# The sample tile of an eight-core encoder layer: its projections as one piece for all channel groups, in place of four units

**Profiler page.** The page is one execution under the profiler, slowest core; times in us unless marked ns, Lnnn a source line. Parts: engine busy times, 40 slices in busy tenths (PEclk is TensorE's granted clock), DMA queues, the critical chain, the costliest instruction groups (busy, mean ns, idle before and its releaser), DMA issues.

```text
span 670.0 us, 11095 instructions; the slowest of 8 cores (667.7 to 670.0 us)
## 1 busy us (share of the span) xinstructions
PE 628.5 (94%) x3208; PEld 295.5 (44%) x3208; DVE 337.5 (50%) x586; ACT 351.2 (52%) x590; POOL 267.8 (40%) x334
## 2 busy tenths in 40 slices
PE   1879869999999999999999999999999999999993
PEld 1334644444444444444444444444444444444441
DVE  2377555545444544455544554444444544454554
ACT  4466575545555554555455555555564444444452
POOL 2145433533364236533364325433553326422442
PEclk9999889999999999999999999999999999999998
DMA  8996992734455433545444445633343333232122
GB/s 243 297 327 217 210 312 72 246 85 126 126 158 126 125 89 97 150 123 125 88 149 127 126 126 127 157 105 89 106 127 59 85 78 88 80 110 66 64 94 94
DMA packets 73129, 90.43 MB, mean 135 GB/s; under 512 B 52704, under 2 KB 53728, under 8 KB 73072
## 3 DMA queue, kind: packets, MB, share of 16 engines
q1 hardware_dynamic: 22288, 75.31, 34.5%
q10 hardware_dynamic: 49632, 12.33, 11.5%
q0 software_dynamic: 1152, 2.10, 2.2%
HBM read 62.02 MB, written 17.48 MB: 119 GB/s over the span
## 4 chain that ended last, share of the span: by engine, by line
PE 84%; issue 4%; DVE 4%; DMA 3%; POOL 2%; ACT 2%; DVEq 0%; SPq 0%; POOLq 0%; ACTq 0%
PE PB L426 42%; PE PB L481 17%; PE PB L488 17%; PE PB L496 4%; DMA hbT<-hb 2%; PE PB L438 1%; DMA xn<-xp 1%; PE PB L470 1%; PE TR L445 1%; POOL sA L1127 1%; DVE tA L893 1%; POOL sB L1127 1%; ACT tA L680 0%; DVE tB L925 0%; POOL xo L1148 0%
## 5 line engine op out<-in xcount | busy, mean ns | idle before, releaser
L426 PE MATMUL PB<-hnT,winA 128*128 128x512 bf16 x992 | 225.9, 381 | 3.2 <-ACT winA L713 3.1
L1088 POOL TENSOR_TENSOR st<-st,nh 128x1 f32<-128x1 f32 x99 | 55.9, 564 | 252.9 <-DVE st L807 118.3
L426 PEld LDWEIGHTS PB<-hnT,winA 128*128 128x128 bf16 x992 | 96.8, 98 | 120.7 <-issue 6.9
L488 PE MATMUL PB<-wgb,hbT 128*128 128x512 bf16 x528 | 119.5, 379 | 2.5 <-DVE hbT L832 1.8
L481 PE MATMUL PB<-woutb,yT 128*128 128x512 bf16 x512 | 115.7, 379 | 1.2 <-DVE yT L944 1.2
L426 PE MATMUL PB<-hnT,winB 128*128 128x512 bf16 x512 | 115.7, 379 | 0.0
L1148 POOL TENSOR_TENSOR xo<-xo,th 128x1024 f32<-128x1024 f32 x32 | 75.3, 2353 | 28.3 <-DVE th L846 28.3
L488 PEld LDWEIGHTS PB<-wgb,hbT 128*128 128x128 bf16 x528 | 51.4, 98 | 65.3 <-issue 3.8
L839 DVE TENSOR_TENSOR xo<-PB,xo 128x512 f32<-128x512 f32 x66 | 45.6, 691 | 65.6 <-PE PB L481 65.6
L481 PEld LDWEIGHTS PB<-woutb,yT 128*128 128x128 bf16 x512 | 50.1, 98 | 61.5 <-issue 1.4
L426 PEld LDWEIGHTS PB<-hnT,winB 128*128 128x128 bf16 x512 | 49.8, 98 | 59.5
(11 more groups left out here) (127 smaller groups left out, 610.0 us busy)
## 6 DMA issues: line engine op xcount, KB each, us to landing
xn<-xp SPq DMA_DIRECT2D x32, 512.0 KB, 6.2
xo<-xp SPq DMA_DIRECT2D x32, 512.0 KB, 4.4
yp<-xo SPq DMA_DIRECT2D x31, 512.0 KB, 3.1
xo<-w_in SPq DMA_DIRECT2D x9, 512.0 KB, 10.6
pin<-ppT SPq DMA_DIRECT2D x8, 512.0 KB, 6.2
yT<-w_in SPq DMA_DIRECT2D x6, 512.0 KB, 10.5
woutb<-w_out POOLq DMA_DIRECT2D x8, 256.0 KB, 14.7
th<-w_in SPq DMA_DIRECT2D x3, 512.0 KB, 10.8
```

The lines of the kernel that those rows point to most:

```text
L426: mm = e.matmul(dst[:, 0:n], lhsT=wts[:, c, k, r * 128:(r + 1) * 128], rhs=src[:, k, 0:n], start=(k == 0), stop=(k == 7))
L488: mm = e.matmul(b[:, :], lhsT=hbT[:, k, :], rhs=wgb[:, k, hf * 512:(hf + 1) * 512], start=(k == 0), stop=(k == 7))
L1088: e.tensor_tensor(out=col, in0=col, in1=nh[:, :], op=ALU.pow).then_inc(done, 1)
```

**Old kernel.**

| | before |
|---|---|
| time, median of 3 runs | 672.17 us (670.23 to 672.32) |
| profiled execution, its own time | 671.75 us |
| its span, slowest core | 670.0 us (all cores 667.7 to 670.0) |
| TensorE (PE) busy | 628.5 us, 94% of the span |
| VectorE (DVE) / ScalarE (ACT) / GpSimd (POOL) busy | 50% / 52% / 40% |
| DMA, mean | 135 GB/s |
| 80 to 100 us of the span: PE busy, granted clock | 14.91 of 20 us, 0.84 |
| 140 to 160 us, a prompt tile | 20.00 of 20 us, 1.00 |

**Reference program.**

```
hn = rmsnorm(h, g_mix)
hA, bA, cA, zA, vB, zB = split(hn @ w_in)        # six sections of 512 channels
u = cA * hA;  c = depthwise width-3 conv(u) + bias;  yA = bA * c * silu(zA)
pooled = trailing mean of vB over 2/4/8/16 frames (by group of 128 channels) - vB
yB = (pooled_g @ pool_w_g) * pool_scale * silu(zB)
h = h + concat[yA, yB] @ w_out
h = h + (p @ w_ple) * sigmoid(rmsnorm(h, g_ple) @ w_ple_gate);  y = rmsnorm(h, g_final)
```

**Change tried.** The sample tile is no longer four units: the prompt tiles' units are numbered alone (32), and between units 3 and 4 stands one piece of work for the sample, in which each of the six sections is 32 matmuls of 128x128 for all four groups into one bank of 512 columns. Each section's work on the other engines is one instruction over 512 columns where the groups need no scalars of their own. The sample's pooling products stand within unit 4, and its buffers are laid out afresh. The next prompt tile's blocks (5 to 8) are transposed between the sections, their normalization and the gate conversions are placed anew (all eight conversions on VectorE), and the loads are reordered. The core of the diff:

```diff
+            def proj_s(sec):
+
+                b = take("S", sec)
+                if sec == 0:
+                    e.wait_ge(v_nT, S0 + 1)
+                for c in range(4):
+                    o = c if sec < 4 else gof(c)
+                    for k in range(8):
+                        if sec < 4:
+                            w = winA[:, c, k, sec * 128:(sec + 1) * 128]
+                        else:
+                            w = winB[:, c, k, (sec - 4) * 128:(sec - 3) * 128]
+                        mm = e.matmul(b[:, o * 128:(o + 1) * 128], lhsT=w, rhs=hnTS[:, k, :],
+                                      start=(k == 0), stop=(k == 7))
+                mm.then_inc(pe_s, 1)
+
+            def pool_mm_s():
+                e.wait_ge(v_spl, 4)
+                b = take("SM")
+                for g in range(4):
+                    mm = e.matmul(b[:, g * 128:(g + 1) * 128], lhsT=pwb[:, g, :], rhs=tB3[:, g * 128:(g + 1) * 128],
+                                  start=True, stop=True)
+                mm.then_inc(pe_sm, 1)
...
-                    if 4 <= n < 8:
-                        n_transposes(tr_at[n])
-                    proj(take("B", n, 0), winB, c, 0, src, T, pe_b)
-                    proj(take("B", n, 1), winB, c, 1, src, T, pe_b)
-                if 4 <= n < 8:
-                    pool_mm(n - 1)
+                    if n == 4:
+                        pool_mm_s()
+                    proj(take("B", n, 0), winB, c, 0, src, 512, pe_b)
+                    proj(take("B", n, 1), winB, c, 1, src, 512, pe_b)
                 if n <= NU and n in w_at and not o_by_dma(w_at[n]):
                     o_transposes(w_at[n])
+                if n == 3:
+                    n_transposes(5)
+                    proj_s(0)
+                    proj_s(1)
+                    n_transposes(6)
+                    pool_mm(3)
+                    for sec in (2, 3, 4):
+                        proj_s(sec)
+                    n_transposes(7)
+                    n_transposes(8)
+                    proj_s(5)
...
+            def u_copy_s():
+                e.wait_ge(g_cch, 2)
+                e.wait_ge(pe_s, 1)
+                e.activation(out=USA[:, :, 2:34], in_=streams(bank("S", 0)[:, :]), func=AF.Copy).then_inc(a_su, 1)
+
+            def conv0_s(c):
+                e.wait_ge(g_ya, 4)
+                e.wait_ge(v_su, 1)
+                e.activation(out=streams(tA3[:, :])[:, 4 * c:4 * c + 4, :], in_=USA[:, 4 * c:4 * c + 4, 0:32],
+                             func=AF.Identity, scale=cw(0, c), bias=cbias(c)).then_inc(a_sc, 1)
+
+            def silu_a_s():
+                e.wait_ge(pe_s, 3)
+                e.activation(out=tA2[:, :], in_=bank("S", 2)[:, :], func=AF.Silu).then_inc(a_sz, 1)
+
+            def v_copy_s():
+                e.wait_ge(g_cch, 2)
+                e.wait_ge(pe_s, 5)
+                e.activation(out=VSA[:, :, 16:48], in_=streams(bank("S", 4)[:, :]), func=AF.Copy).then_inc(a_sv, 1)
+
+            def silu_b_s():
+                e.wait_ge(v_m, 4)
+                e.wait_ge(pe_s, 6)
+                e.activation(out=tB1[:, :], in_=bank("S", 5)[:, :], func=AF.Silu).then_inc(a_szb, 1)
...
-            for n in range(4, NS_DONE):
-                u_copy(n)
-                square1(norm_at[n])
-                conv0(n)
-                silu_a(n)
-                v_copy(n)
-                scale1(norm_at[n])
-                if n >= 5:
-                    convert_gate(2 * (n - 5) + 1)
-                silu_b(n)
-            for n in range(NS_DONE, NU):
...
+            u_copy_s()
+            square1(7)
+            for c in range(4):
+                conv0_s(c)
+            scale1(7)
+            silu_a_s()
+            square1(8)
+            v_copy_s()
+            scale1(8)
+            square1(9)
+            silu_b_s()
+            scale1(9)
+            for n in range(4, NU):
...
+            def pooled_s():
+
+                V1, V0 = VSA[:, 4:8, :], VSA[:, 0:4, :]
+                a1 = sA[:, 384:520].rearrange("p (s t) -> p s t", s=4)
+                b1 = sB[:, 384:512].rearrange("p (s t) -> p s t", s=4)
+                a0 = sA[:, 384:512].rearrange("p (s t) -> p s t", s=4)
+                e.wait_ge(a_sv, 1)
+                e.wait_ge(v_pl, 4)
+                e.wait_ge(pe_m, 4)
+                e.tensor_tensor(out=a1, in0=V1[:, :, 14:48], in1=V1[:, :, 13:47], op=ALU.add).then_inc(v_ss, 1)
+                e.wait_ge(v_ss, 1)
+                e.tensor_tensor(out=b1, in0=a1[:, :, 2:34], in1=a1[:, :, 0:32], op=ALU.add).then_inc(v_ss, 1)
+                e.wait_ge(v_ss, 2)
+                e.tensor_tensor(out=a0, in0=V0[:, :, 16:48], in1=V0[:, :, 15:47], op=ALU.add).then_inc(v_ss, 1)
+                pool_out_s(1, b1)
+                e.wait_ge(v_ss, 3)
+                pool_out_s(0, a0)
+                for g in (3, 2):
+                    e.wait_ge(g_ss, 4 if g == 3 else 7)
+                    pool_out_s(g, sums_s(g)[1][:, :, 16:48])
+
+            def mix_b_s():
+                e.wait_ge(a_szb, 1)
+                e.wait_ge(pe_sm, 1)
+                for g in range(4):
+                    e.scalar_tensor_tensor(out=yTS[:, 4 + g, :], in0=bank("SM")[:, g * 128:(g + 1) * 128],
+                                           scalar=pscale(g), in1=tB1[:, g * 128:(g + 1) * 128], op0=ALU.mult,
+                                           op1=ALU.mult).then_inc(v_sm, 1)
...
-            for n in range(4, NS_DONE):
-                u_mul(n)
-                stat1(norm_at[n])
-                taps(n)
-                b_mul(n)
-                copy_hnT(tr_at[n])
-                pooled(n - 1)
-                if n >= 5:
-                    convert_gate(2 * (n - 5))
-                if gof(n) < 2:
-                    window_sum(n)
-                mix_b(n - 1)
-            for n in range(NS_DONE, NU):
+            copy_hnT(5)
+            pooled(3)
+            copy_hnT(6)
+            stat1(7)
+            u_mul_s()
+            for c in range(4):
+                taps_s(c)
+            mix_b(3)
+            b_mul_s()
+            stat1(8)
+            for k in (0, 1):
+                convert_gate(k)
+            copy_hnT(7)
+            copy_hnT(8)
+            stat1(9)
+            for k in (2, 3):
+                convert_gate(k)
+            for n in range(4, NU):
                 if n - 1 in w_at:
                     if not o_by_dma(w_at[n - 1]):
                         copy_hbT(w_at[n - 1])
                     stat2(w_at[n - 1])
-                if n == NS_DONE + 1:
-                    e.wait_ge(g_st, 8)
+                if n == 5:
+                    e.wait_ge(g_st, 2)
+                    e.wait_ge(v_spl, 4)
                     for k in (0, 1):
                         convert(("ple", k), wpb[:, k, :], 0.5)
                 u_mul(n)
-                pooled(n - 1)
+                if n == 4:
+                    pooled_s()
+                else:
+                    pooled(n - 1)
                 if n in tr_at and not n_by_dma(tr_at[n]):
                     copy_hnT(tr_at[n])
                 taps(n)
                 if n in g_at:
                     gate_ple(g_at[n])
-                mix_b(n - 1)
+                if n >= 5:
+                    mix_b(n - 1)
                 if n in norm_at:
                     stat1(norm_at[n])
                 b_mul(n)
-                if n == NS_DONE:
-                    convert_gate(6)
+                if n == 4:
+                    for k in (4, 5):
+                        convert_gate(k)
                 add_out(w_at[n])
+                if n == 4:
+                    for k in (6, 7):
+                        convert_gate(k)
+                    mix_b_s()
...
+            def sums_of_sample():
+                e.wait_ge(a_sv, 1)
+                e.wait_ge(v_pl, 4)
+                done = 0
+                for g in (3, 2):
+                    for s, (out, in0, in1) in enumerate(sums_s(g)[0]):
+                        if s > 0:
+                            e.wait_ge(g_ss, done)
+                        e.tensor_tensor(out=out, in0=in0, in1=in1, op=ALU.add).then_inc(g_ss, 1)
+                        done += 1
...
-            for n in range(NU):
+            e.tensor_copy(out=USA[:, :, 0:2], in_=cu).then_inc(g_cch, 1)
+            e.tensor_copy(out=VSA[:, :, 1:16], in_=cv).then_inc(g_cch, 1)
+            for n in range(4):
+                if n >= 1:
+                    v_hist(n - 1)
+                if n == 1:
+                    pow1(S0)
+                if n == 3:
+                    pow1(5)
+                mix_a(n)
+                if n == 3:
+                    pow1(6)
+                if n == 2:
+
+                    e.wait_ge(a_sq1, 4)
+                    e.wait_ge(a_hsq, 1)
+                    for k in range(8):
+                        e.dma_start(out=woutb[:, k, :], in_=w_out[k * 128:(k + 1) * 128, :]).then_inc(d_wo, 16)
+                if gof(n) >= 2:
+                    window_sum(n)
+            v_hist(3)
```

(119 more changed lines are left out.)

285 lines of the change are left out of this document (146 added, 139 removed).

**After the run.** The edit saved 1.3% of the run time.

The changed kernel takes 0.9874 of the time before (95% interval 0.986 to 0.9888): 662.12, 662.99 and 663.75 us against a median of 671.68 us, that is 663.2 us by the ratio, 8.5 us less.

What follows compares the result with a forecast made beforehand. TensorE, busy for 94% of the span, was taken as the bound; 9.1 + 1 less 3 less 0.5, about 6.6 us, with perhaps 1 or 2 from earlier pooling, gave about 7.5 us gain: 664.7 us, range 660.5 to 668.5.

Steps and rivals of the forecast that it cites:

- The waits that go: In the sample tile's four units, TensorE's waits of 2.37, 1.02, 1.74 and 2.31 us for VectorE's pooled tile go: 7.4 us.
- The slow clock: Next prompt tile's first 16 full matmuls save 1.7 us, the stretch after the first wait perhaps 1; new wait returns 0.5.
- The saving reaches the end: TensorE bounds every unit after the sample stage, so its saving there, up to 9.1 us, should reach the end.
- The new wait: Between scaling the next prompt tile's third and fourth blocks, ScalarE has 3.5 us of work; TensorE waits about 3 us.
- Earlier pooling of the last prompt unit: Pooling the last prompt unit before the sample earlier may add 1 or 2 us to the gain.
- The way to the other side: Eight gate conversions on VectorE, four before work TensorE needs; late loads stall TensorE, about 676 us; chance of slower 0.04.

**Why the prediction was right, and where its reasons were not.**

**Main cause.** The kernel became 8.5 us faster (ratio 0.9874) because TensorE, which bounds everything behind this stage, no longer stands still for the sample's pooled tiles and runs less of its work at the lower clock. On one core (core 3) the stage from the sample's first work to the end of the next prompt tile's first unit fell from 40.03 to 32.14 us: idle time 8.35 to 3.11 us, busy time for the same matmuls 31.68 to 29.03 us. All of the idle time before but 0.02 us is five waits that end on a pooled tile, and none of these is left. That such waits reach the end was shown by putting one back: with the pooling products right behind the sample's last section, all else of the change kept, TensorE waited 3.29 us for the pooled tile and, as a side effect of the edit, 3.30 us for the PSUM bank of its result, each with slow matmuls behind, and the kernel took 672.17 us, all of the gain gone. Which part of the change freed the pooled tiles, the one piece or the new order of the other engines' work, was not taken apart.

**The waits that go (7.4 us predicted).** Right. The four waits were 7.53 us on this core, and a fifth of 0.80 us for the last sample unit, left out of the sum, went too.

**The slow clock (about 2.7 us to go, 0.5 us to come back).** Right in direction, and near in its balance on core 3. There the stretches behind the first and the last wait before took 1.6 and 1.7 us longer than the same matmuls at full speed; the one behind the new wait takes 1.5 us longer (transposes and 32 short matmuls in 3.73 us, against 2.23 us on core 1). That is 1.8 us of the 2.65 us of busy time; the rest is not shown to be the clock. On five other cores nothing came back. Behind the last wait before, 16 full matmuls ran at a granted clock of 0.67 of 2.4 GHz and took 5.30 us; after the change the same 16 run at 1.00 and take 3.62 us. The Trainium skill ("TensorE: Matmul & The Clock Gate", Part 1: The HAM clock gate) has two levels, 1.2 and 2.4 GHz, the lower one after idleness. The trace agrees: the slow stretches behind waits have 0.55 to 0.72 in the mean, as a stay at the lower level and a return within the stretch would give.

**The saving reaches the end.** Right: on core 3 the stage is 7.89 us and the span 7.4 us shorter, and the time of the slowest core 8.5 us. In all nine kernels the stage on that core and the time move together within 2 us. And within one execution, that of the four sample units with all their edits, the four cores with a slow stretch behind the last wait had spans of 665.2 to 665.9 us, the four without one 662.5 to 663.8 us.

**The new wait (about 3 us predicted).** Size and place were right, 2.53 us in front of the transposes of the next tile's fourth block; the reason was wrong, so the size came out by luck. The prediction had it that ScalarE has two evictions and two norm passes, 3.5 us, between the scaling of the third and the fourth block. With only ScalarE's order changed, so that nothing stands between the two, the wait was still 2.52 us (and the kernel took 665.08 us, because the next block's norm then came late). The prediction also put all four normalizations of the next tile inside the sample's matmuls; the first block's was done ahead of them, and the second's but for its scaling. The chain of waits of the changed kernel shows what set the wait (start, duration, what):

```profile
78.55 0.14 DVE st L861
78.70 0.61 DVE pT L1001
79.34 0.05 issue
79.39 0.50 ACT tA L742
...
82.16 0.35 DVE tA L1008
...
82.88 0.14 DVE yT L992
...
83.54 0.12 DVE tA L1017
...
84.14 0.15 DVE st L861
84.33 0.08 issue
84.43 1.22 POOL st L1213
85.69 0.04 issue
85.74 1.16 ACT hn L634
```

The block's statistics (L861 at 84.14) stand in VectorE's queue behind the sample's u product, four pairs of taps, the mix of unit 3 and the product with bA; then GpSimd's power takes 1.22 us where it mostly takes 0.55 us, and only then can ScalarE scale. With ScalarE's order changed, the silu and the eviction, whose matmuls were done, stood behind a scaling that waited 3.63 us. The Trainium skill states that VectorE and ScalarE take their work strictly in order ("TensorE: Matmul & The Clock Gate", Architectural detail), and the trace agrees. Moving the statistics and the copies forward as well cut the wait to 0.94 us, but 1.02 us came in front of the next block, and the kernel took 662.50 us: the wait was not worth the 2 to 3 us expected.

**Earlier pooling of the last prompt unit (1 or 2 us more).** Counted twice: that is the first of the four waits. The fifth wait, 0.80 us, took its place in the sum. So the gain of 7.5 us is close to the 8.5 us measured partly by luck: a term counted twice stands for one that was left out.

**The way to the other side (conversions on VectorE late for their loads, 676 us).** It did not come: no wait of TensorE in this stage ended on a conversion, and the time was 663.2 us. The 676 us were not worked out from any row. The conversions may have had a small part in the new wait: the power of 1.22 us ran beside two of them on VectorE.

**Would the four units have done?** Only in part. With the pooled tile made early in VectorE's order, the kernel with four units took 668.77 us; with the silus and the conv sum of each unit in columns of their own besides, 667.76 us; with ScalarE's conversions moved out as well, 668.04 us. The second agrees with a loop between ScalarE and VectorE through reused work tiles (silu to silu 5.5 us, then 4.6 us), though the two times differ by no more than their intervals; the third brought no gain, with a norm pass that now waited 1.17 us for its block to land. In all three TensorE then waits 2.27 to 2.51 us on core 3 at the end of the stage for the copy of the next tile's last block, with a slow stretch behind (in the third on four of the eight cores). The one piece has more: a stretch of short matmuls with no product of its own to wait for, and the first two of the next tile's norms done ahead of it, but for one scaling. Which of the two is worth how much was not tried apart. Splitting the seven 512-column instructions into four each gave 664.97 us (ratio 0.9901), so the longer instructions are worth some 2 us of the gain, 0.3 to 3.3 us by the intervals. The new order of the loads was not tried alone.

**What to carry to other kernels.**

When small pieces of work each end in a product that waits for another engine, put the pieces of TensorE's work together and place the dependent product behind other long work; count the slow matmuls behind each wait as part of its price. Before blaming the engine that a wait names, follow the chain behind it: here ScalarE was named, and VectorE's queue and GpSimd's power had set the time. A product moved in the order also takes its PSUM bank with it, and who frees that bank must be looked up first.

**What the runs showed of the hardware that was not expected.**

Of ten waits of TensorE of 2.19 to 2.66 us in these traces (core 3 of each), seven had a slow stretch behind them and three had none (2.52, 2.52 and 2.66 us); both of 3.3 us had one, and behind waits of 0.8 to 1.74 us the next matmuls ran at full speed. The length of the wait does not decide it alone: in one execution of the changed kernel a wait of 2.53 us had a slow section behind it on core 3 and none on cores 1 and 2, and with the 512-column instructions split waits of 2.94 and 3.20 us on cores 1 and 7 had none, one of 2.92 us on core 0 had one. So a kernel with a wait of some 2.5 us pays 1.5 to 2.8 us more on some cores, and the slowest core counts. A single core's trace can be the exception, so a stage is compared on all of them.

GpSimd's power on a 128x1 tile, 0.55 us as a rule, took 1.22 us on each of the changed kernel's eight cores while VectorE converted gate weights; with these conversions placed behind the copies it took 0.55 us.

TensorE also stood still for 0.58 to 1.39 us on core 3 in the stage of the changed kernel and its variants for a reason that the profile calls "issue", where it waited for nothing shown, each time after the same 10 matmuls of the third section; its cause stays open. In the changed kernel it cost nothing by itself: this gap and the wait for block 8 behind it add up to 3.11 to 3.21 us on each of cores 0 to 5 (gaps of 0.58 to 1.68 us), so a longer gap only shortens the wait.
